# Value projections moved into the seven-product gathering stage, and the state-space output projection split into two passes

## The diff under test

The values of the eight heads are four more pairs of the gathering stage, ahead of the nine others; their results go to a DRAM tensor `vd`, and the attention stage reads one head's values back at a time, in place of its `fv` projections. The key projections move by one step among the query blocks. The state-space projection goes over all eight blocks for the first 512 tokens and then again for the second, so its weights (and the gate's) lie twice in the stream and are split twice. The operands of the first pass are free after it, and the combinations P6 and P4 are made there during the second pass. The pairs of the gathering stage now go strictly one after the other; the weight slots lie elsewhere, and only the first is filled within the projection stage.

```diff
-SEVEN = [(("fz", n), ("fz", n + 1)) for n in range(0, 8, 2)] + [(("gs", n), ("gs", n + 1)) for n in range(1, 7, 2)] + [
+SEVEN = [(("fv", h), ("fv", h + 1)) for h in range(0, 8, 2)] + [(("fz", n), ("fz", n + 1)) for n in range(0, 8, 2)] + [(("gs", n), ("gs", n + 1)) for n in range(1, 7, 2)] + [
...
-    add("gs", W, None, 1024, (G_LOG, G_LOG + 128))
-    full("ps", "w_proj_ssm_2", None, 1024, 0, 8)
-    first = {"fz": Z_ATT, "gs": G_LOG, "ga": G_LOG + 1024}
+    for hf in range(2):
+        add("gs", W, None, 1024, (G_LOG, G_LOG + 128))
+        full("ps", "w_proj_ssm_2", None, 1024, 0, 8)
+    first = {"fv": V_ATT, "fz": Z_ATT, "gs": G_LOG, "ga": G_LOG + 1024}
     for pair in SEVEN:
         add("seven", W, None, 1024, *((first[nm] + 128 * n, first[nm] + 128 * n + 128) for nm, n in pair))
     for h in range(8):
-        for nm, c in (("fq", Q_ATT), ("fk", K_ATT), ("fv", V_ATT)):
+        for nm, c in (("fq", Q_ATT), ("fk", K_ATT)):
...
-        YS = Y([P, 8, T], F32R), Y([P, 8, T], F32R)
+        YS = [(Y([P, 8, H], F32R), Y([P, 8, H], F32R)) for _ in range(2)]
 
         def stage_ssm_out():
-            GS, PSM = BLK["gs"][0], BLK["ps"]
-            T_ = tmps([((n, hf), (f"md{(2 * n + hf) % 4}", n, hf)) for n in range(8) for hf in range(2)])
+            GS, PSM = BLK["gs"], BLK["ps"]
+            users = [(n, hf) for hf in range(2) for n in range(8)]
+            T_ = tmps([((n, hf), (f"md{n % 4}", n, hf)) for n, hf in users])
...
+            def half_block(i, hf, hi, lo, need, frees):
+
+                nk, m, wh, wl = block(i)
+                b = bank[i] = next_bank(*every)
+                on.wait_ge(pe, "whi", i)
+                on.wait_ge(pe, low(i), i)
+                wait_bank(b)
+                for k in range(8):
+                    for event in need(k, hf):
+                        on.wait_ge(pe, *event)
+                    t = mm3(ps[:, b, :], wh[:, k, :], wl[:, k, :], hi(k), lo(k), k == 0, k == 7)
+                t.then_inc(*on.up(pe, "mm", i, 1))
+                freed[b] = frees
+
...
             def tensor():
                 for hf in range(2):
-                    bank[GS, hf] = lin(GS, hf, next_bank(*every), Uh, Ul, need_c, [("gate s", hf)])
+                    half_block(GS[hf], hf, lambda k: Uh[:, k, half(hf)], lambda k: Ul[:, k, half(hf)], need_c, [("gate s", hf)])
                     bank["S", hf] = next_bank(*every)
                     total("S", hf, bank["S", hf], RA, ("acc", "S", 7, hf))
-                for n in range(8):
-                    for hf in range(2):
-                        bank[PSM[n], hf] = lin(PSM[n], hf, next_bank(*every), *YS, need_y, [("ssm", n, hf)])
-                    if n == 5:
-                        ada_sums(next_bank(*every))
+                    for n in range(8):
+                        half_block(PSM[n + 8 * hf], hf, lambda k: YS[hf][0][:, k, :], lambda k: YS[hf][1][:, k, :], need_y, [("ssm", n, hf)])
+                        if hf and n == 0:
+                            ada_sums(next_bank(*every))
+                    on.ends(pe, "ssm half", hf)
                 on.ends(pe, "end ssm", "pe")
...
+                        ac.activation(YS[hf][0][:, k, :], XS[:, k, half(hf)], ACT.Identity, scale=v("ssn", k)).then_inc(*on.up(ac, "uh", "S", k, hf))
                 for hf in range(2):
-                    if hf:
-                        w_hi(GS + 2)
                     to, before = T_[0, hf]
-                    on.wait_ge(ac, "mm", GS, hf)
+                    on.wait_ge(ac, "mm", GS[hf], 1)
                     on.wait_ge(ac, *before)
-                    ac.activation(to, ps[:, bank[GS, hf], :], ACT.Sigmoid, bias=bgn[:, 0:1]).then_inc(*on.up(ac, "gate s", hf))
+                    ac.activation(to, ps[:, bank[GS[hf]], :], ACT.Sigmoid, bias=bgn[:, 0:1]).then_inc(*on.up(ac, "gate s", hf))
                     rstd("S", hf, bank["S", hf], RA, T)
-                for n in range(8):
-                    w_hi(PSM[n] + 2)
-                    if n == 6:
-                        for j in range(2):
-                            x_hi("P7", j)
-                        for x in range(2):
-                            weight_hi(x)
+                    w_hi(GS[hf] + 2)
+                    for n in range(8):
+                        w_hi(PSM[n + 8 * hf] + 2)
+                        if hf and n in (2, 4, 6):
+                            for j in range(2):
+                                x_hi({2: "P7", 4: "P6", 6: "P4"}[n], j)
+                weight_hi(0)
                 on.ends(ac, "end ssm", "ac")
...
+                for n, hf in users:
+                    to, before = T_[n, hf]
+                    by = to if n == 0 else RA[:, half(hf)]
+                    on.wait_ge(dv, "mm", PSM[n + 8 * hf], 1)
+                    if n == 0:
+                        on.wait_ge(dv, "gate s normed", hf)
+                    else:
+                        on.wait_ge(dv, *before)
+                        on.wait_ge(dv, "rstd", "S", hf)
+                    dv.tensor_tensor(to, ps[:, bank[PSM[n + 8 * hf]], :], by, ALU.mult).then_inc(*on.up(dv, "ssm", n, hf))
+                    if hf == 0:
+                        ada_step(n)
+                    elif n == 1:
                         ada_out()
                         for j in range(2):
                             quadrant((1, 1), j, "P7", fh)
                             quadrant((0, 1), j, "P7", fl)
                             combine("P7", j, fh["P7"], fl["P7"], ALU.subtract)
+                    elif n == 2:
+                        for j in range(2):
+                            quadrant((0, 0), j, "P6", fh)
+                            combine("P6", j, fl["P7"], fh["P6"], ALU.add)
                         weight_add(0, "P7")
+                    elif n == 3:
                         for j in range(2):
                             x_lo("P7", j)
+                    elif n == 4:
+                        for j in range(2):
+                            quadrant((1, 0), j, "P4", fl)
+                            combine("P4", j, fl["P4"], fl["P6"], ALU.subtract)
+                    elif n in (5, 6):
+                        for j in range(2):
+                            x_lo({5: "P6", 6: "P4"}[n], j)
                 on.ends(dv, "end ssm", "dv")
...
                 for hf in range(2):
-                    if hf:
-                        w_lo(po, GS + 2)
+                    w_lo(po, GS[hf] + 2)
                     to = T_[0, hf][0]
                     on.wait_ge(po, "gate s", hf)
                     on.wait_ge(po, "rstd", "S", hf)
                     po.tensor_tensor(to, to, RA[:, half(hf)], ALU.mult).then_inc(*on.up(po, "gate s normed", hf))
-                for n in range(8):
-                    w_lo(po, PSM[n] + 2)
-                    if n == 6:
-                        for x in range(2):
-                            weight_lo(x)
+                    for n in range(8):
+                        if hf and n == 7:
+                            weight_lo(0)
+                        w_lo(po, PSM[n + 8 * hf] + 2)
...
+                w_load(GS[0] + 4)
+                on.wait_ge(sp, "ul", "S", 7, 1)
+                for k in range(3):
+                    ada_load(k)
+                for n, hf in users:
+                    if (n, hf) == (0, 1):
+                        w_load(GS[1] + 4)
+                    w_load(PSM[n + 8 * hf] + 4)
+                    on.wait_ge(sp, "ssm", n, hf)
+                    sp.dma_start(md[n, :, half(hf)], T_[n, hf][0]).then_inc(*on.landed(sp, f"md{n % 4}", n, hf))
+                    if hf == 0 and n < 5:
+                        ada_load(n + 3)
+                    if hf and n in (1, 2):
+                        pair_load(n - 1)
...
         S7 = region(OO + 16384)
-        slots = [(S7([P, 4, P], F32R), S7([P, 4, P], F32R)) for _ in range(2)]
-        pair_raw = [S7([P, 2 * T])]
+        pair_raw = [S7([P, 2 * T]) for _ in range(2)]
         S7 = region(YO + 49152)
-        pair_raw.append(S7([P, 2 * T]))
-        slots += [(S7([P, 4, P], F32R), S7([P, 4, P], F32R)) for _ in range(2)]
         scaled = [S7([P, H]) for _ in range(2)]
+        spare = [(S7([P, 4, P], F32R), S7([P, 4, P], F32R)) for _ in range(4)]
+        slots = [spare[3]] + spare[0:3]
         tiles = [t[:, :] for t in tmp] + [RA[:, half(hf)] for hf in range(2)]
 
-        ORDER = [(p, q) for q in ("P1", "P2", "P7") for p in (0,)] + [(1, "P1"), (1, "P2"), (1, "P7")]
-        ORDER += [(p, q) for q in PRODUCTS[3:] for p in range(2)] + [(p, q) for p in range(2, len(SEVEN)) for q in PRODUCTS]
+        ORDER = [(p, q) for p in range(len(SEVEN)) for q in PRODUCTS]
 
         def pair_load(p):
...
-                on.wait_ge(sp, "ul", "S", 7, 1)
-            elif p == 1:
-                on.wait_ge(sp, "end ssm", "pe")
+            if p < 2:
+                on.wait_ge(sp, "sums/ada", 2)
...
                 on.wait_ge(ac, "mm/seven", *ORDER[x - 4])
-            elif x < 2:
-                on.wait_ge(ac, "sums/ada", 2)
```

(145 more changed lines are left out.)

6 lines of the change are left out of this document (removed).

## The computation

```python
proj = jnp.einsum("bsd,de->bse", h, w_in)
z_ssm, xbc, dt_raw, q, k, v, z_att, f_logit, g_logit = jnp.split(proj, offsets, axis=-1)
y_ssm = _ssd_branch(z_ssm, xbc, dt_raw, conv_w, conv_b, dt_bias, a_log, d_skip, ssm_norm_w)
y_att = _fox_branch(q, k, v, z_att, f_logit, b_f)      # 8 heads of 128, softmax, times silu(z_att)
g_ssm, g_att = jnp.split(jax.nn.sigmoid(g_logit + b_gate), N_BRANCHES, axis=-1)
merged = g_ssm * jnp.einsum("bse,ed->bsd", y_ssm, w_proj_ssm) + g_att * jnp.einsum("bse,ed->bsd", y_att, w_proj_att)
x = x + gate[:, None, :] * jnp.einsum("bsd,de->bse", merged, w_out)
```

## Where the time went without the edit

| | before |
|---|---|
| median of 3 runs | 2794.96 us (2793.74 to 2798.78) |
| profiled execution | 2794.93 us, span 2793.6 us |
| TensorE busy | 2697.8 us (97%) |
| VectorE, ScalarE, GpSimd busy | 1683.9, 1388.7, 910.7 us |
| chain that ended last | TensorE 88%, VectorE 5%, ScalarE 3% |
| DMA | 167.68 MB, mean 60 GB/s |

### Its profile

The page is one execution under the profiler, slowest core; times in us unless marked ns, Lnnn a source line. Parts: engine busy times, 40 slices in busy tenths (PEclk is TensorE's granted clock), DMA queues, the critical chain, the costliest instruction groups (busy, mean ns, idle before and its releaser), DMA issues.

```text
span 2793.6 us, 36562 instructions
## 1 busy us (share of the span) xinstructions
PE 2697.8 (97%) x13692; PEld 2250.3 (81%) x13692; DVE 1683.9 (60%) x2861; ACT 1388.7 (50%) x2550; POOL 910.7 (33%) x745
## 2 busy tenths in 40 slices
PE   8999989999999999999998999998999999999997
PEld 7878878777788888888886778777788888888886
DVE  6767775643288888887557875556552444443344
ACT  5768864435367767775346335542442343334222
POOL 0434441223366655563122221123541111111431
PEclk9999999999999999999999999999999999999999
DMA  3101132221100000003211310033342110010242
GB/s 136 42 31 42 42 125 70 85 83 39 38 13 10 11 11 10 11 31 113 74 48 35 114 38 23 23 128 106 113 147 93 47 33 29 31 31 31 83 151 76
DMA packets 62367, 167.68 MB, mean 60 GB/s; under 512 B 7024, under 2 KB 15856, under 8 KB 61040
## 3 DMA queue, kind: packets, MB, share of 16 engines
q1 hardware_dynamic: 62192, 165.34, 17.3%
HBM read 139.10 MB, written 26.21 MB: 59 GB/s over the span
## 4 chain that ended last, share of the span: by engine, by line
PE 88%; DVE 5%; ACT 3%; POOL 2%; issue 1%; DMA 0%; POOLq 0%; ACTq 0%; DVEq 0%
PE ps L344 82%; PE ps L462 4%; PE ps L3012 1%; PE ps L788 1%; ACT t L328 1%; POOL t L1328 1%; POOL t L1332 1%; POOL t L1780 0%; DVE t L3370 0%; DMA t<-in_wflat 0%; DVE t L2338 0%; DVE t L919 0%; DVE t L888 0%; POOL t L1330 0%; DVE t L1907 0%
## 5 line engine op out<-in xcount | busy, mean ns | idle before, releaser
L344 PE MATMUL ps<-t,t 128*128 128x512 f32 (+8 forms) x11804 | 2539.4, 374 | 71.3 <-POOL t L2691 10.3
L344 PEld LDWEIGHTS ps<-t,t 128*128 128x128 f32 (+4 forms) x11804 | 2049.5, 185 | 491.4 <-issue 67.4
L335 POOL TENSOR_TENSOR t<-t,t 128x1024 fp32r<-128x1024 f32 (+2 forms) x151 | 323.8, 2145 | 1102.8 <-ACT t L328 746.8
L328 ACT ACTIVATE t<-t 128x1024 fp32r<-128x1024 f32 (+2 forms) x187 | 167.9, 898 | 413.0 <-PE ps L344 412.5
L1720 DVE TENSOR_TENSOR t<-ps,t 128x512 fp32r<-128x512 f32 x256 | 164.6, 684 | 33.2 <-ACT t L1628 32.0
L1780 POOL TENSOR_SCALAR t<-t,t 128x1024 f32<-128x1024 f32 x128 | 144.3, 1127 | 118.7 <-DVE t L1726 113.7
L462 PE MATMUL ps<-t,t 128*128 128x128 f32 x1176 | 157.5, 274 | 11.9 <-POOL t L1780 9.6
L462 PEld LDWEIGHTS ps<-t,t 128*128 128x128 f32 x1176 | 132.4, 140 | 31.1 <-issue 15.2
L1733 DVE TENSOR_REDUCE t<-ps 128x1 f32<-128x1024 f32 x128 | 154.2, 1205 | 0.6 <-PE ps L344 0.6
L1636 ACT ACTIVATE t<-ps,t 128x1024 f32<-128x1024 f32 x128 | 143.0, 1117 | 3.5 <-DVE t L1733 3.3
L1628 ACT ACTIVATE t<-ps 128x512 fp32r<-128x512 f32 x256 | 139.1, 591 | 9.8 <-PE ps L462 5.8
(11 more groups left out here) (245 smaller groups left out, 2538.8 us busy)
## 6 DMA issues: line engine op xcount, KB each, us to landing
t<-in_wflat SPq DMA_DIRECT2D x138, 512.0 KB, 3.6
t<-in_wada SPq DMA_DIRECT2D x48, 256.0 KB, 4.8
t<-in_wflat SPq DMA_DIRECT2D x9, 1024.0 KB, 5.9
t<-in_xT SPq DMA_DIRECT2D x16, 512.0 KB, 7.3
md<-t SPq DMA_DIRECT2D x30, 256.0 KB, 2.7
t<-md SPq DMA_DIRECT2D x30, 256.0 KB, 3.9
t<-in_wflat SPq DMA_DIRECT2D x32, 128.0 KB, 2.0
hd<-t SPq DMA_DIRECT2D x8, 512.0 KB, 3.1
```

Source lines behind the costliest of these rows:

```text
L328: ac.activation(parts(i)[0][:, 0:n], raw[i % 2][:, 0:n], ACT.Copy).then_inc(*on.up(ac, "whi", i))
L335: e.tensor_tensor(lo[:, 0:n], raw[i % 2][:, 0:n], hi[:, 0:n], ALU.subtract) \
L344: return pe.matmul(o, l, r, start=start, stop=stop)
```

## Measured

New time over old: 1.0061, so slower.

The changed kernel takes 2813.74 us (median of 4 runs, 2810.06 to 2814.22) against 2795.32 us before: 18.4 us more, ratio 1.0061 with a 95% interval of 1.0046 to 1.0076. The profiled execution after took 2810.06 us with a span of 2808.8 us, 15.2 us above the span before. As a time, the interval of the change is 13 to 21 us.

A forecast was written before the change was run, and what follows sets the result against it. The prediction took TensorE to bound the kernel where the change acts; its terms, -11 - 10 + 12 + 3 + 4 + 11, summed to +9 us, and it forecast 2803 us, range 2792 to 2814.

The forecast's parts named there:

- TensorE's own work, -11 us: Sixteen value projections leave attention (87 us), four pairs enter the gathering stage (76 us): 11 us less TensorE work.
- Start of the gathering stage, -10 us: At the gathering stage's start, combinations made earlier cut about 15.7 us of lost time to about 5: 10 us gained.
- First pass of the state-space projection, +12 us of gap and 3 of clock: TensorE waits 12 us for the second weight block, ready near 1847.4 us, with perhaps 3 us of slower clock behind.
- Second pass, +4 us: In the state-space projection's second pass, the same order of work as in the first costs about 4 us.
- Attention, +11 us: In attention, values wait for the split of the transposed probabilities, roughly 2 us in each of six heads: 11 us.
- The strongest way to the other side: ScalarE and VectorE split probabilities fast enough; attention keeps its full 11 us saving, ending near 2790 us; chance of faster 0.15.

## Looking back

### Why the prediction was right in direction and range, and where its terms were off

The main cause first. In the profiled executions the change saves about 11 us of TensorE's work and loses about 28 us to new waits and a slower clock: 18.1 in attention and 13.9 in the state-space projection, less 4.1 gained at the start of the gathering stage. In attention a head has four projections left, instead of six, to put between its steps, and the change left the place between the last scores and the values empty: the key projection that stood there moved one step on. TensorE now waits there, 1.87 us in each of six heads, for ScalarE and VectorE to split the transposed probabilities. With only the values and that key projection moved the kernel took 8.1 us more (2803.93 us against 2795.87), and with the key projection alone put back the changed kernel took 2805.44 us, 8.8 us less of excess. No run moved the values and left the key projection where it was; by these two numbers that kernel would be about level with the one before (an estimate). In the state-space projection, half the work per weight block left a 9.17 us gap before the second block; the two passes alone made the kernel 10.7 us slower (2806.56 us). The sum of the two is 18.8 us against the measured 18.4, and a kernel with both waits repaired, the key projection put back and two weight blocks split earlier, takes as long as the one before (2797.05 against 2796.05 us).

The forecast was 2803 us, 8 us more than before (its terms add up to 9), with a range to 2814; the time was 2813.74 us. So the direction and both main costs were right, but the slowdown was more than twice the one forecast and the time lies only just inside the range. Term by term:

- TensorE's own work, -11 us: right. 28 products of 2.72 us came in (76.2 us) and 16 projections of 5.44 us went (87.0 us), both from the spacing of rows in the steady stretches, with a product the 12 multiplies of one of the seven and a projection 24.
- Start of the gathering stage, -10 us: it was -4.1. The forecast took the loss from 15.7 us down to 5. In truth 12.1 us stay: 4.35 us until the stage's first weight block is split, and 7.7 us more inside (265.0 us from the last multiply of the state-space projection to the end of the attention stage's first query projection of 512 tokens, less 4.35, 91 products of 2.72 us and that projection's 5.4). The combinations made ahead moved work to VectorE, but VectorE was still busy for 17.45 of the first 19.3 us, with the last combination and with the weights' sums, and the wait of 2.52 us came behind it. The granted clock was 0.85 there: 60 multiplies took 16.82 us where 13.6 would do at 0.226 each. So of the 7.7 us, 2.52 are a wait and about 3.2 slower clock, for which this term of the forecast had nothing.
- That term also rested on a miscount. The forecast let the stage begin at the 0.94 us gap in the rows of the kernel before and counted 84 multiplies, seven products, from there. Two of the first products had already run ahead of the gap: ScalarE's next weight block, which follows the last projection multiply, began at 1928.21 us. Counted back from the attention stage, nine products were done by 1968.3 us, in 40.2 us. The loss is 15.7 us either way, since the two products that were not counted ran without a wait: the miscount did no harm, by luck. Over the whole stretch of 192.9 us, 16.1 us were lost before, against 12.1 after.
- First pass of the state-space projection, +12 us of gap and 3 of clock: mechanism right, the second block was ready 23.8 us behind the first multiply, as forecast. The gap was 9.17 us and not 12 because TensorE was slower to get there: 14.64 us for the two half blocks at a granted clock of 0.81, where 11 were reckoned at full clock. The rows of the kernel before already held that (145 multiplies in 36.52 us there, 0.252 each). The clock behind the gap cost 2.7 us; the 3 us forecast for it had no row behind them, so that they came this near was luck.
- Second pass, +4 us: there was no such gap. By then the sixteen scalings that stood ahead of the gate in the first pass were done, ScalarE had loaded the gate's table ahead of its wait (load at 1888.37 us, activation at 1892.67), and TensorE had the sums of the modulation, a small step put in here, to do behind the first block. A wait of 1.25 us came instead. The profile puts it down to ScalarE, but the block that TensorE starts there lacked GpSimd's low part (1920.87 to 1923.97 us), late because its high part had stood behind the copy of a combination on ScalarE. Together the projection stage paid 13.9 us where 19 were forecast.
- Attention, +11 us: it was 18.1. The place was right: 1.87 us in each of six heads, where roughly 2 were forecast. But a head took 44.86 us against 53.2 less two projections of 5.44, which is 42.3: about 2.5 us lost in each, and not 2, chiefly because smaller waits of 0.25 and 0.15 us opened at the step that lost the value projection. The first head gave back 0.9 us less than the work taken out, and one fall of the clock (0.84 in 11 us, around 2370 us) cost about 1.5. With the key projection back between the scores and the values a head took 43.44 us, still 1.1 us above its work.

The errors partly cancelled: the gathering stage gained 6 us less and attention lost 7 us more than forecast, and the projection lost 5 less. The strongest way to the other side that was named, the splits being fast enough to leave no wait, did not come: they take 1.02 and 1.22 us in a row and four multiplies cover 0.84.

Left open: the timed runs of the changed kernel lie mostly near 2814 us and its profiled one at 2810; the stretches above are of the latter, and where the other 4 us go was not seen. They need not be the change's: in the seven profiled executions the state-space projection, ahead of which the change does nothing, began anywhere from 1822.42 to 1829.34 us. Counted from there to the end, the kernel before takes 969.8 us, the changed one 16.6 us more, the one with only the values and the key projection moved 5.7, and the one with only the two passes 10.1; with both waits repaired 2.1 are left. So the traces say what the timed runs say: the two parts add up, and both repairs together take nearly all of it back.

### What to carry to other kernels

Work taken out of a full engine is a saving only where no other engine was being waited for behind it: before moving a projection out of a pipelined stage, list what it stood between, and price the chain (here a copy of 1.02 and a difference of 1.22 us behind 0.84 us of cover, in each of six heads). Splitting a stage by halves doubles the blocks and halves the cover behind each, so the next block's preparation has to move ahead of everything that used to fit beside two halves; moving two conversions ahead was worth 10.7 us. Which place between the steps is left empty counts too: one key projection moved back by a step was worth 8.8 us. Work prepared earlier on a helper engine shortens a start only as far as that engine does not still bound it (here 4.1 us of the 10 hoped for).

### What was not expected of the hardware

GpSimd and VectorE hold each other up. In the steady gathering stage a GpSimd difference of 128x512 takes 1.29 us; at its start, beside VectorE's sums and differences of 128x1024, two take 4.49 us. Just before, two VectorE differences took 4.99 us (the longer one 3.39) beside a GpSimd difference of 128x1024, which itself took 3.34 us where it took 2.40 in the earlier trace rows; one such VectorE difference took 1.23 us before (timelines of GpSimd and VectorE after, then VectorE before):

```profile
1944.33 4.99 DVE L2739 TENSOR_TENSOR t<-t,t 128x1024 fp32r<-128x1024 f32 x2
1944.89 3.34 POOL L337 TENSOR_TENSOR t<-t,t 128x1024 fp32r<-128x1024 f32 x1
...
1948.20 4.49 POOL L2709 TENSOR_TENSOR t<-t,t 128x512 fp32r<-128x512 f32 x2
...
1980.56 1.29 POOL L2709 TENSOR_TENSOR t<-t,t 128x512 fp32r<-128x512 f32 x1 [1.43 <-ACT t L2703]
```

```profile
1944.88 1.23 DVE L2717 TENSOR_TENSOR t<-t,t 128x1024 fp32r<-128x1024 f32 x1 [0.67 <-ACT t L2783]
```

The kernel with two weight blocks split earlier shows it once more. There GpSimd's low parts came beside VectorE's low parts of the scaled operands, and eight of these took 9.26 us, the longest 2.88, where sixteen took 10.69 us, 0.74 each, in the changed kernel beside an idle GpSimd (timeline of that run, then of the changed kernel):

```profile
1833.49 2.41 POOL L337 TENSOR_TENSOR t<-t,t 128x1024 fp32r<-128x1024 f32 x1 [13.69 <-ACT t L330]
1833.97 9.26 DVE L2576 SCALAR_TENSOR_TENSOR t<-t,t,t 128x512 fp32r<-128x512 f32 x8 [0.41 <-ACT t L2553]
...
1839.27 2.75 POOL L337 TENSOR_TENSOR t<-t,t 128x1024 fp32r<-128x1024 f32 x1 [3.37 <-ACT t L330]
```

```profile
1827.58 10.69 DVE L2573 SCALAR_TENSOR_TENSOR t<-t,t,t 128x512 fp32r<-128x512 f32 x16 [0.91 <-ACT t L2553]
```

The Trainium skill's page "GPSIMD Engine Reference", section "8. Key points", says that GpSimd shares its SBUF interfaces with VectorE and contends with VectorE instructions that have two SBUF inputs; these rows agree. Once this lay on TensorE's path: the low part that it waited 1.25 us for, late in the second pass, took 3.10 us beside VectorE's combinations. It may also be part of why preparing more on these two engines gained so little at the start of the gathering stage; no run took the contention away there, so that is not shown.
